# Reordering the SSD stage of a hybrid decoder layer: exponentials apart, the gate's root sooner, dt one block later in the first stage

**Trace summary.** How to read it: one execution, slowest core, us unless ns; L and a number is a source line. 1 busy time by engine, 2 the same in 40 slices (tenths; PEclk the granted TensorE clock), 3 DMA queues, 4 the chain that set the end, 5 groups by cost and what they waited for, 6 DMA issues and landing times.

```text
span 3846.2 us, 57686 instructions; the slowest of 8 cores (3809.6 to 3846.2 us)
## 1 busy us (share of the span) xinstructions
PE 3298.3 (86%) x19536; PEld 1843.6 (48%) x19536; DVE 1992.2 (52%) x2997; ACT 1445.5 (38%) x2315; POOL 974.4 (25%) x1016
## 2 busy tenths in 40 slices
PE   0598999999999888467777789799899999999999
PEld 0244444444444444245554455366565665646534
DVE  0466777666666655356656666411443343434327
ACT  1445555555555543234434355411221120202351
POOL 0003333323333220444544345400200000000014
PEclk9999999999999987778898899699899999999999
DMA  8412333323333422421220321155343535444335
GB/s 181 116 42 84 92 96 93 97 84 88 90 96 106 117 75 56 111 54 23 56 45 12 67 34 29 30 111 112 66 76 61 91 60 92 81 73 72 66 64 135
DMA packets 105207, 301.27 MB, mean 78 GB/s; under 512 B 12408, under 2 KB 56536, under 8 KB 101720
## 3 DMA queue, kind: packets, MB, share of 16 engines
q0 software_dynamic: 33952, 140.33, 20.6%
q1 hardware_dynamic: 70968, 157.24, 14.1%
HBM read 429.45 MB, written 8.39 MB: 114 GB/s over the span
## 4 chain that ended last, share of the span: by engine, by line
PE 65%; DVE 9%; DMA 8%; issue 8%; ACT 5%; POOL 3%; DVEq 0%; SPq 0%; ACTq 0%; POOLq 0%
PE psum L474 16%; PE psum L1696 16%; PE psum L1707 8%; PE psum L1613 6%; DMA arena<-xT 5%; PE psum L806 5%; PE psum L1873 3%; DMA arena<-x_rows 3%; PE psum L1349 2%; PE psum L413 2%; DVE arena L1064 2%; DVE arena L544 1%; POOL arena L302 1%; PE psum L489 1%; PE psum L500 1%
## 5 line engine op out<-in xcount | busy, mean ns | idle before, releaser
L474 PE MATMUL psum<-arena 128*128 128x483 bf16 x4800 | 1076.7, 378 | 6.4 <-DVE arena L318 6.4
L544 DVE SCALAR_TENSOR_TENSOR arena<-psum,arena 128x480 f32<-128x480 f32 x900 | 641.9, 713 | 378.6 <-ACT arena L514 348.8
L474 PEld LDWEIGHTS psum<-arena 128*128 128x128 bf16 x4800 | 470.4, 100 | 504.1 <-issue 38.7
L1696 PE MATMUL psum<-arena 128*128 128x344 bf16 x4224 | 625.7, 310 | 12.1 <-DVE arena L1769 12.0
L1696 PEld LDWEIGHTS psum<-arena 128*128 128x128 bf16 x4224 | 411.0, 97 | 226.5 <-issue 20.6
L514 ACT ACTIVATE arena<-psum,arena 128x480 f32<-128x480 f32 x300 | 224.3, 748 | 438.2 <-PE psum L474 438.2
L806 PE MATMUL psum<-arena 128*128 128x345 bf16 (+1 forms) x1920 | 329.3, 329 | 14.7 <-DVE arena L1064 13.0
L1707 PE MATMUL psum<-arena 128*128 128x512 bf16 x1408 | 315.4, 384 | 10.0 <-DVE arena L1778 5.8
L1726 ACT ACTIVATE arena<-psum,arena 128x1026 f32<-128x1026 f32 x88 | 106.2, 1207 | 565.3 <-PE psum L1696 565.3
L1747 DVE SCALAR_TENSOR_TENSOR arena<-psum,arena 128x1026 f32<-128x1026 f32 x88 | 113.2, 1286 | 335.3 <-ACT arena L1726 335.3
L806 PEld LDWEIGHTS psum<-arena 128*128 128x128 bf16 x1920 | 198.0, 104 | 131.8 <-issue 20.8
(11 more groups left out here) (216 smaller groups left out, 4003.3 us busy)
## 6 DMA issues: line engine op xcount, KB each, us to landing
arena<-x_rows SPq DMA_DIRECT2D x120, 484.0 KB
arena<-xT SPq DMA_DIRECT2D x240, 241.5 KB, 4.4
arena<-w_up POOLq DMA_DIRECT2D x88, 512.0 KB, 5.1
arena<-w_down POOLq DMA_DIRECT2D x32, 704.0 KB, 6.8
arena<-w_ssd POOLq DMA_DIRECT2D x40, 512.0 KB, 7.5
arena<-w_out POOLq DMA_DIRECT2D x16, 1024.0 KB, 8.6
arena<-w_qk POOLq DMA_DIRECT2D x20, 512.0 KB, 5.2
arena<-xT SPq DMA_DIRECT2D x48, 171.0 KB, 2.9
```

What stands on the lines that cost most here:

```text
L474: i_ = pe.h.matmul(out=ps_pj[c % 4][:, 0:NC], lhsT=Wp[:, i, k, :], rhs=xn[ti % 3][:, k, :], start=k == 0, stop=k == 15)
L544: ve.h.scalar_tensor_tensor(out=acc1[c % 4][:, :], in0=ps_pj[c % 4][:, k:k + TL], scalar=cw[:, cblk, k:k + 1], in1=acc1[c % 4][:, :], op0= ...
L1696: i_ = pe.h.matmul(out=bank(F % 2 * 3 + tt)[:, 0:344], lhsT=wup[F % 5][:, k, :], rhs=xn2[:, k, 342 * tt:342 * tt + 344], start=k == 0, sto ...
```

**Starting point.**

| | before |
|---|---|
| time, median of 3 | 3836.77 us (3836.07 to 4256.12) |
| profiled execution | 3847.23 us |
| its span, slowest core | 3846.2 us |
| PE busy | 3298.3 us (86%) |
| DVE busy | 1992.2 us (52%) |
| ACT busy | 1445.5 us (38%) |
| POOL busy | 974.4 us (25%) |
| PE busy, 600 to 900 us (prefix) | 278.68 of 300 us, granted clock 0.97 |
| PE busy, 1700 to 1800 us (ssd) | 79.22 of 100 us, granted clock 0.88 |

**Reference program.**

```python
# one layer; D_MODEL 2048, SEQ 8192, 32 SSD heads of 64, 4 groups, state 128
a_in = rmsnorm(h, attn_norm_g)
z, xbc, dt_raw, q, k, v = split(a_in @ w_in)
xbc = silu(causal_dwconv4(xbc, conv_w, conv_b))
xs, B, C = split(xbc)
dt = softplus(dt_raw + dt_bias);  a = -exp(a_log)
# SSD, by chunks, per head: cs = cumsum(dt * a) within the chunk
#   decay_in = exp(cs[l] - cs[s]), l >= s       (the "seg" exponentials)
#   y  = (C B^T * decay_in) (dt x) + exp(cs) * C h_prev
#   h  = h_prev * exp(cs_last) + B^T (exp(cs_last - cs) * dt x)
y = (y + d_skip * xs) * silu(z)                 # the gate
y_ssm = rmsnorm(y, in 4 groups of 512) * ssm_norm_g   # the root: rsqrt(mean(y^2) + eps)
y_att = sliding_window_attention(q, k, v, sinks)
h = h + concat(y_ssm, y_att) @ w_out
h = h + conv_gated_ffn(h)
h = h + sigmoid(rmsnorm(h) @ w_ple_gate) * rmsnorm(p @ w_ple_proj)
```

**Change tried.** In the prefix, the dt projection (f 18) and its softplus move to f 19, the running sum to f 20, the exponential of the remainders to f 21, the chunk decay and the last product from f 20 and 21 to f 22, the transposes to f 23 and the last copy to f 24.

In the ssd stage, all three seg products and their exponentials of a tile are now made at the end of that same tile, after U(7), U(8) and U(9), and not one at its end and two behind U(0) and U(1) of the next. On ScalarE they stand between the SiLUs of z. The root of the gated norm (`act_rg`, a Ln and an Exp) moves from behind the last SiLU of z to behind the SiLU of block 4. The bank of dt changes from 5, shared with the chunk output, to 4, shared with the seg products, and the waits follow. The decay of a chunk state (`act_decb`) stands later, and VectorE adds the first chunk's state behind the taps of block 3.

```diff
@@ prefix, ScalarE, TensorE and VectorE steps
-        elif f == 18:          # dt: ScalarE and TensorE
+        elif f == 19:
-        elif f == 20:          # ScalarE: exp of the remainders
+        elif f == 21:
-        elif f == 21:          # ScalarE: exp of the decay
+        elif f == 22:
-        elif f == 20:          # TensorE: decay matmul
+        elif f == 22:
-        elif f == 22:          # TensorE: transposes
+        elif f == 23:
-        elif f == 19:          # VectorE: mask, a*dt, running sum
+        elif f == 20:
-        elif f == 21:
+        elif f == 22:
-        elif f == 23:
+        elif f == 24:
-                pe_front(c // 6, 18 + c % 6)
-            if c >= 40 and c % 20 < 4 and c < NB:
+                pe_front(c // 6, 19 + c % 6)
+            if c >= 40 and c % 20 < 5 and c < NB:
@@ ssd
-    b_dt = bank(5)
+    b_dt = bank(4)
@@ def pe_dt(tt):
-        pe.wait_ge(v_ytk, 3 * (tt - 1))
+        pe.wait_ge(a_e, 6 * tt)
@@ def pe_chunk_out(T, c):
-        pe.wait_ge(v_tk, min(T + 2, 3))
-        pe.wait_ge(a_dcb, min(T + 2, 3))
@@ def pe_ssd():
             U(0)
             if chunks:
                 pe_chunk_in(T - 1, 0)
-                pe_seg(T - 1, 1)
             U(1)
             if chunks:
                 pe_chunk_in(T - 1, 1)
-                pe_seg(T - 1, 2)
...
             if chunks:
                 pe_chunk_state(T - 1, 2)
+            if T < 12:
+                pe_seg(T, 0)
             U(8)
             if chunks:
                 pe_yt(T - 1, 0)
+            if T < 12:
+                pe_seg(T, 1)
             U(9)
             if chunks:
                 pe_yt(T - 1, 1)
             if T < 12:
-                pe_seg(T, 0)
+                pe_seg(T, 2)
@@ def act_ssd():
                 act_tapm(T, 0)
-            if chunks:
-                act_seg(T - 1, 1)
-            if P:
                 act_tapm(T, 1)
-            if chunks:
-                act_seg(T - 1, 2)
-            if P:
                 act_silum(T, 0)
                 act_tapm(T, 2)
                 act_silum(T, 1)
-            if T < 3:
-                act_decb(T)
...
                 act_silum(T, 2)
+            if T < 3:
+                act_decb(T)
...
                 act_silum(T, 4)
+            if T >= 2:
+                act_rg(T - 2)
             if chunks:
                 act_sbf(T - 1, 2)
             if P:
                 act_zsilu(T, 0)
                 act_silum(T, 5)
                 act_zsilu(T, 1)
+            if P:
+                act_seg(T, 0)
                 act_zsilu(T, 2)
+                act_seg(T, 1)
                 act_zsilu(T, 3)
+                act_seg(T, 2)
             if chunks and T % 3 and T < 12:
                 act_sbf(T, 0)
-            if T >= 2:
-                act_rg(T - 2)
-            if P:
-                act_seg(T, 0)
@@ def dve_ssd():
             if chunks:
                 dve_chunk_out(T - 1, 0)
-                dve_state2(T - 1, 0)
...
                 dve_tapm(T, 3)
             if chunks:
+                dve_state2(T - 1, 0)
                 dve_chunk_in(T - 1, 2)
```

More of the change, by code:

```diff
@@ L404, in pe_front @@
             i_.then_inc(p_rb.sem, 1)
-        elif f == 18:
+        elif f == 19:
             pe.wait_ge(s_w[0], 16)
@@ L516, in act_prefix @@
             if c < 12:
-                act_front(c // 6, 18 + c % 6)
-            if c >= 40 and c % 20 < 4 and c < NB:
+                act_front(c // 6, 19 + c % 6)
+            if c >= 40 and c % 20 < 5 and c < NB:
                 act_front(c // 20, 20 + c % 20)
@@ L572, in dve_prefix @@
             if c < 12:
-                dve_front(c // 6, 18 + c % 6)
-            if c >= 40 and c % 20 < 4 and c < NB:
+                dve_front(c // 6, 19 + c % 6)
+            if c >= 40 and c % 20 < 5 and c < NB:
                 dve_front(c // 20, 20 + c % 20)
```

**Estimate beforehand.** The prediction took TensorE to set the pace of both stages, and counted its waits and what follows them. Ssd 67 + 10 + 8 - 30 = 55 us and prefix 45 us sum to 100 us: 3737 us, range 3685 to 3790.

**Effect.** New time over old: 0.9553, so faster.

The changed kernel takes 3664.8 us (3663.7 to 3666.9) where the one before takes 3836 to 3837 us: a ratio of 0.9553, 95% interval 0.9526 to 0.9581. Disturbed executions are left out on both sides.

The account below looks back on a forecast made before the run.

Parts of the forecast that it names:

- The prefix: Prefix stage: shorter TensorE waits at dt and at the decay matmul, 45 us saved after 10 us that appear elsewhere.
- 35 us for waits at dt: Prefix: of 41.9 us that dt waits for GpSimd's normalised input, about 35 us go with one more block.
- 20 us at the decay: Prefix: of 29.8 us in 15 waits of the decay matmul, about 20 us go with one more block.
- 10 us for waits that would appear elsewhere: Prefix: 10 us taken off the saving, as waits that come up at other places.
- one of 10 us in ssd: Ssd: units behind the output-transpose waits took 4.12 us where others took 2.5; some 10 us more may come back.
- The root: Ssd: gated norm's root behind block 4 removes nearly all 67 us at the output transposes, plus 10 us from units behind.
- The rest of the ssd edits: Ssd: alternating exponentials and SiLUs cost 30 us at the tiles' ends; dt waiting for the exponentials instead saves 8 us.
- the tile's end: Ssd: state copy, third seg product and next tile's first tap come 1 to 2 us late; 2.5 us a tile, 30 us.
- dt's bank: Ssd: of 20.0 us waited at the chunk output, 8 us saved, because dt now waits for the exponentials instead.
- The strongest way against the forecast: Ssd tile ends: alternating tables make ScalarE the limit; all 92 us land, prefix gain lost too, about 3850 us.

**Why the prediction was wrong: the side right, the prefix's clock left out.**

The whole change takes 0.9553 (0.9526 to 0.9581) of the time before, about 3665 us against 3837. The forecast was 3737 us, a gain of 100. The median core gained 165 us in the profiled executions (3822.6 to 3657.7).

**The main cause.** TensorE waited less in two places, at dt and the decay in the prefix and at the output transposes in ssd, and most of these waits took time at the low clock with them. Its idle time fell by 59 us in the prefix and 55 in ssd, and the matmuls that ran at the low clock by 55 and 38 us. With only the prefix part (dt one block later, the decay matmul two), the kernel took 3745 to 3746 us, about 93 us less. With only the root of the gated norm moved sooner, it took 0.9775 (0.9751 to 0.9800), 86 us less. With both and nothing else it took 0.9540 (0.9509 to 0.9571), which is all of the gain. The other edits, the exponentials apart among them, brought nothing that can be measured. Against the 100 us of the forecast the prefix gave some 43 more, the other ssd edits cost nothing where 22 had been charged, and the root gave 3 more.

**The prefix, forecast 45 us, measured 88: the step that failed.** The prediction counted 35 us for waits at dt and 20 us at the decay, and took off 10 us for waits that would appear elsewhere. It gave the clock no term in this stage, though it had one of 10 us in ssd. Two things were mis-sized.

- Idle time of TensorE in the prefix fell from 118.3 to 58.9 us, 59 us and not 45. Of the new waits, 9.2 us at the transposes behind the decay came up, near the 10 that had been taken off. But 10.4 us is all that was left at dt (41.9 for GpSimd and 9.8 for VectorE before), and nothing at the decay (29.8 before). The 9.8 us were in no term of the forecast.
- Time at the low clock, granted 0.5 or 1.2 GHz, fell from 104.1 to 42.7 us. In 55.0 us of this TensorE was at work (89.3 to 34.3), and at half speed that is 27 or 28 us more. With the 59 us this makes 87, and 88 were measured.

That the clock is a cost of its own, and not only a sign of waiting, was shown by filling the prefix waits of the kernel before with products that are overwritten. It made 286 more matmuls and was faster, 0.9927 (0.9889 to 0.9965). Its dt products took 3.42 us where they had taken 5.10 us behind a wait of 3.12 us. The Trainium skill puts the penalty of such time at the time itself x (1 - K/N), which is one half at 1.2 GHz ("TensorE: Matmul & The Clock Gate", Terms); for the 61.4 us less of low time in the prefix this gives 31 us, beside 88 - 59 = 29 measured. In ssd the trace does not agree: with the root alone moved it gives 31 us for 61.8 us, where the clock was worth 18, since in 23 of them no matmul ran.

The forecast had the sign of this for ssd only, where it read a unit of 4.12 us against 2.5. The prefix's rows stood in the same trace: sixteen dt products of 5.10 us right behind the wait, where a full block of sixteen took 3.47 us, and a granted clock of 0.97 and not 1.00 over 300 us of steady work.

**The root, forecast 77 us with its clock, measured 80.** This step was right in mechanism, and its sum is close in part by luck, since its terms were off both ways. VectorE could not evict the first half of the outputs before the norm of the tile before was applied, and that waited for a Ln and an Exp which ScalarE made only behind the last SiLU of z. Moved alone, the root cut the wait at the transposes from 67.0 to 3.0 us and the ssd units from 527.5 to 453.2 us, and what lies behind them by 6.0. The idle time fell by 56.5 us and not by 67, as TensorE then waited 38.8 us at the chunk state where it had waited 29.7. The low clock gave 18 us and not 10: low time fell by 61.8 us, but only 38.5 of them had matmuls at work (74.1 to 35.6), and half of that is 19.

**The rest of the ssd edits, forecast at a loss of 22 us (30 for the tile's end with its table loads, less 8 for dt's bank), measured at none beyond the interval.** The whole change stands at 0.9553 (0.9526 to 0.9581), and without these edits at 0.9540 (0.9509 to 0.9571). The count of loads was near (68 more where 72 had been forecast, of 1283 ns each, 87 us more of ScalarE), but 20 of them came with the root, which gained. The other 48, 62 us of ScalarE, came with the exponentials apart. Two groups of after, the loads ahead of seg's exponentials and ahead of z's SiLUs (count, busy us, mean ns, idle us before):

```profile
L950 ACT ACT_TABLE_LOAD x36 | 46.2, 1283 | 0.9 <-PE psum L829 0.3
L943 ACT ACT_TABLE_LOAD x34 | 43.6, 1283 | 1.9
```

They fill time in which ScalarE had waited for TensorE's units. Its waits at the taps and at z's SiLUs, 99.6 and 85.6 us before, are 75.7 and 66.2 us with prefix part and root only, and 35.9 and 10.7 us after. One tile's end shows it:

```profile
1785.88 1.28 ACT L950 ACT_TABLE_LOAD   x1
1786.31 3.29 DVE L1107 SCALAR_TENSOR_TENSOR arena<-arena 128x342 bf16<-128x342 f32 x4
1787.18 0.99 ACT L950 ACTIVATE arena<-psum 114x456 bf16<-114x456 f32 x2
...
1788.32 1.28 ACT L943 ACT_TABLE_LOAD   x1
...
1790.09 1.28 ACT L950 ACT_TABLE_LOAD   x1
1791.08 0.47 PE L861 MATMUL psum<-arena 114*128 114x114 bf16 x6
1791.38 0.99 ACT L950 ACTIVATE arena<-psum 114x456 bf16<-114x456 f32 x2
...
1792.08 0.81 PE L829 MATMUL psum<-arena 114*114 114x456 bf16 x2 [0.53 <-ACT arena L950]
```

ScalarE is without a pause from load to load, and TensorE waits 0.53 us for it. Also, the norm's four VectorE products (L1107) now start at 1786.31, 4.8 us ahead of the second transposes (L861) at 1791.08. Over the stage ScalarE costs TensorE 7.0 us at seg, 7.4 us at dt's bank and 6.9 us more at the state copy, while the edits that came with it take away 19.9 us at the chunk output and 3.7 us at the chunk state. The 8 us for dt's bank were about right: 19.9 us went, 7.4 came at dt, and the two groups of sixteen dt matmuls behind these waits took 4.12 and 4.72 us in place of 2.49, 3.9 us more. What was too large is the 30 us for the tile's end, where the waits at seg and at the state copy add 13.9 us. In the whole, the changed kernel's ssd units are 8.9 us longer than those of the kernel with prefix part and root only, and what lies behind them is 6.0 us shorter. Which of the small edits earned or cost what was not tried one by one.

**The strongest way against the forecast**, ScalarE as the limit at each tile's end, did not come. It is 25.8 us busy in 38 us of two tiles' border (1768 to 1806 us), and the waits it causes are at most 1.1 us each, but for two of up to 3.7 us at dt. By the forecast's own terms (67 + 10 + 8 = 85 us won in ssd, 92 lost, nothing from the prefix) that case would be 3837 - 85 + 92 = 3844 us, where it said about 3850.

**A rest of some 6 us** between the 171 of the times and the 165 of the median core is the spread of the cores. In one execution before, of 3837.9 us, the slowest core took 14.6 us more than the median one; in one after, of 3663.7 us, 6.7. What narrows it was not tried. The profiled execution before is a further 10 us longer than the times above (3847.2 against 3836 to 3837), and there core 5 ran 111 us, nearly all in its prefix, at a granted clock of 0.81 while core 1 had 0.97. The stretch from 1400 to 1500 us, core 5 first and then core 1 (busy us of PE, PEld, DVE, ACT and POOL, then the granted clock, the DMA share and GB/s):

```profile
1400.00:1500.00 100.00, 95.89 (x447) 45.40 (x446) 60.49 (x92) 47.27 (x75) 12.81 (x11) 0.81 0.10 36
```

```profile
1400.00:1500.00 100.00, 89.90 (x491) 45.01 (x489) 66.45 (x103) 50.33 (x80) 10.19 (x9) 0.97 0.11 36
```

Core 5 is busier there and yet makes 447 matmuls where core 1 makes 491. No core of the profiled execution after shows such a stretch, but four of the eight do in the one with the waits filled, so it is no mark of the kernel before alone.

**What to carry to other kernels.**

Price a wait of the engine that sets the pace as its length plus the low-clock time behind it. In the prefix before, the sixteen matmuls behind a wait of 3 to 5 us took 1.4 to 2.0 us more than the 3.42 us of steady work in all twelve tiles of one core that had such a wait (on another core in eleven of twelve), and in the whole stage the clock gave 29 us on top of 59 us of waiting. Count only the low time in which matmuls run: what lies in the wait is paid for already. Before a whole set of edits is credited, follow the longest wait back through every engine: one move of two small ScalarE operations brought 86 us, and a larger reordering beside it nothing that was measured. Work added to an engine that waits for the slow one, here 62 us of table loads, can be free, and is priced by the waits that it would cause, not by its sum.

**What the runs showed of the hardware that was not expected.**

- 286 added matmuls made the kernel faster, 0.9927 (0.9889 to 0.9965), since they kept TensorE at 2.4 GHz through most of the waits of 2 to 5 us: the low time of the prefix fell from 104.1 to 44.4 us.
- A table load costs what its row says. ScalarE's SiLU ends at 1785.87 us, the load starts at 1785.88, lasts 1.28 us, and the exponential starts at 1787.18. In one core's trace of the changed kernel every one of the loads ends 11 or 12 ns before the next instruction starts. The Trainium skill has the load at about 1283 ns, and with a drain of about 1380 ns at 2.66 us a switch ("ScalarE: Activation LUTs", What ACT_TABLE_LOAD costs). The load agrees to the nanosecond; of the drain no time shows in the rows, and some 1.3 us a switch is what they bear out.
- Two of eight cores, 4 and 5, ran at a granted clock of 0.81 for 95 and 111 us in the profiled execution of the kernel before, and the other six at no time. Blocks of sixteen matmuls then took 4.15 us in place of 3.47. With the waits filled, cores 2 and 3 had 161 us of it in their prefix, which took 1353 and 1366 us where the other six had 1327 to 1342, and cores 0 and 1 had 58 and 43 us near the end. Each time it was a pair of neighbours and not a whole die.
